# A two-block transformer step on one core: norms by token, paired first units, and constant products between the steps of the norms

**Trace summary.** The page is one execution under the profiler, slowest core; times in us unless marked ns, Lnnn a source line. Parts: engine busy times, 40 slices in busy tenths (PEclk is TensorE's granted clock), DMA queues, the critical chain, the costliest instruction groups (busy, mean ns, idle before and its releaser), DMA issues.

```text
span 1866.4 us, 33557 instructions
## 1 busy us (share of the span) xinstructions
PE 1757.4 (94%) x13960; PEld 1699.9 (91%) x13960; DVE 1259.6 (67%) x1807; ACT 887.4 (48%) x1440; POOL 126.4 (7%) x92
## 2 busy tenths in 40 slices
PE   3799799999979999999999999999699999999997
PEld 3799799999969999999999999999599999998896
DVE  7787789796677767767767756655665565655654
ACT  8444344454445535445445445434443644456542
POOL 0002331023330000000000000000200000000000
PEclk8798899899979999999999999999899999999999
DMA  9897678677916657667667655545245444663331
GB/s 385 285 383 288 229 241 291 223 256 264 312 60 229 223 194 232 219 192 229 221 194 230 218 184 181 188 153 168 68 140 174 146 130 135 221 209 113 108 119 46
DMA packets 102822, 377.13 MB, mean 202 GB/s; under 512 B 11536, under 2 KB 11664, under 8 KB 102544
## 3 DMA queue, kind: packets, MB, share of 16 engines
q1 hardware_dynamic: 102672, 374.99, 60.0%
HBM read 372.85 MB, written 2.10 MB: 201 GB/s over the span
## 4 chain that ended last, share of the span: by engine, by line
PE 47%; issue 45%; DVE 4%; ACT 2%; POOL 1%; DMA 0%; SPq 0%; ACTq 0%; DVEq 0%; POOLq 0%
PE ps L560 12%; PE ps L561 11%; PE ps L562 11%; PE ps L638 3%; PE ps L598 1%; PE ps L672 1%; ACT masks L1123 1%; PE ps L657 1%; PE ps L591 1%; PE ps L680 1%; DVE ada_acc L1417 1%; POOL probs L1957 1%; PE ps L622 1%; DVE probs L1458 0%; DVE rstd L1446 0%
## 5 line engine op out<-in xcount | busy, mean ns | idle before, releaser
L560 PE MATMUL ps<-h_hi,w_hi 128*128 128x256 f32 x3264 | 952.4, 292 | 19.4 <-DVE h_lo L1469 10.0
L561 PE MATMUL ps<-h_lo,w_hi 128*128 128x256 f32 x3264 | 929.9, 285 | 0.0
L562 PE MATMUL ps<-h_hi,w_lo 128*128 128x256 f32 x3264 | 929.4, 285 | 0.0
L1402 DVE TENSOR_TENSOR w_lo<-raw,w_hi 128x1024 fp32r<-128x1024 f32 x481 | 592.1, 1232 | 330.0 <-ACT w_hi L1020 327.7
L1020 ACT ACTIVATE w_hi<-raw 128x1024 fp32r<-128x1024 f32 x512 | 540.2, 1057 | 423.6 <-PE ps L562 418.6
L560 PEld LDWEIGHTS ps<-h_hi,w_hi 128*128 128x128 f32 x3264 | 631.8, 194 | 30.7 <-issue 22.2
L561 PEld LDWEIGHTS ps<-h_lo,w_hi 128*128 128x128 f32 x3264 | 632.9, 194 | 1.8
L562 PEld LDWEIGHTS ps<-h_hi,w_lo 128*128 128x128 f32 x3264 | 632.5, 194 | 0.0
L1417 DVE SCALAR_TENSOR_TENSOR ada_acc<-raw,c_act,ada_acc 128x1024 f32<-128x1024 f32 x180 | 232.8, 1312 | 2.5 <-DMA raw<-in_ada 2.3
L560 PE MATMUL ps<-g_hi,w_hi 128*128 128x256 f32 x704 | 201.2, 286 | 3.7 <-DVE g_lo L1747 3.7
L562 PE MATMUL ps<-g_hi,w_lo 128*128 128x256 f32 x704 | 199.0, 283 | 0.0
(11 more groups left out here) (206 smaller groups left out, 1327.1 us busy)
## 6 DMA issues: line engine op xcount, KB each, us to landing
raw<-in_weights SPq DMA_DIRECT2D x512, 512.0 KB, 4.2
raw<-in_ada SPq DMA_DIRECT2D x192, 512.0 KB, 4.9
x<-in_x SPq DMA_DIRECT2D x1, 2048.0 KB, 17.5
out_y<-x SPq DMA_DIRECT2D x4, 512.0 KB, 2.6
consts<-in_consts SPq DMA_DIRECT2D x1, 863.5 KB, 5.9
params<-in_params SPq DMA_DIRECT2D x1, 593.5 KB, 4.2
probs<-in_pos_q SPq DMA_DIRECT2D x1, 128.0 KB, 2.2
probs<-in_pos_k SPq DMA_DIRECT2D x1, 32.0 KB, 1.9
```

The source lines that it names most:

```text
L560: nc.tensor.matmul(out, wh, hi[:, k, :], start=start, stop=False)
L561: nc.tensor.matmul(out, wh, lo[:, k, :], start=False, stop=False)
L562: last = nc.tensor.matmul(out, wl, hi[:, k, :], start=False, stop=stop)
L1402: V.tensor_tensor(w_lo[:, h % W_SLOTS, :], raw[:, raw_slot("w", h), :], w_hi[:, h % W_SLOTS, :].bitcast(F32), ALU.subtract).then_inc(lo_dv ...
```

**Old kernel.**

| | us |
|---|---|
| median of three runs | 1862.68 |
| the profiled execution, its own time | 1868.41 |
| its span | 1866.4 |
| TensorE busy (matmul) | 1757.4 (94% of the span) |
| VectorE busy | 1259.6 (67%) |
| ScalarE busy | 887.4 (48%) |
| GpSimd busy | 126.4 (7%) |

**Reference program.**

```python
def first_block(x, c, ...):
    mod = silu(c) @ ada_w + ada_b
    sh_a, sc_a, g_a, sh_f, sc_f, g_f = jnp.split(mod, 6, axis=-1)
    h = modulate(rms_norm(x, attn_pre_norm), sh_a, sc_a)   # h * (1 + scale) + shift
    y = hybrid_mixer(h, ...)                # w_in, latent norms q and kv, attention, w_o
    x = x + g_a * rms_norm(y, attn_post_norm)
    h = modulate(rms_norm(x, ffn_pre_norm), sh_f, sc_f)
    y = conv_geglu_ffn(h, w_up, conv_w, conv_b, w_down)
    return x + g_f * rms_norm(y, ffn_post_norm)

def second_block(x, ...):
    h = rmsnorm(x, norm_g)
    ...                                     # h @ w_in_2, three attentions, gates
    x = x + concat([y_a, y_b]) @ w_out_2
    return rmsnorm(x, final_g)
```

**Change tried.** The y and x norms between the parts are taken by token. `token_sums` uses the squares as the stationary operand and one column of ones, so that the sums of 128 tokens come out one to a partition, 128x2 in all for mean, root (with the epsilon as its bias) and reciprocal, and `widen` multiplies a broadcast column with the identity to spread the result over 128x256 in PSUM. ScalarE scales y by its column (`weigh`), and VectorE multiplies and adds in chunks of four or two tiles; GpSimd no longer takes part. `paired_units` runs the first two units of the feed-forward part and of the second block together, tile by tile of h, in two banks; their weights are stored interleaved. `keep_going` is a product of the matrix of ones with itself, in fours, into a bank that is not read; it stands between the last modulation items of the start and between the steps of the norms. The modulation items of the first slabs are ordered by kind, one `mod_sum` of each pair is done earlier, part of the parameters and constants (about 1.33 of 1.49 MB) is loaded later, the angles are made later, and the latent norms stand a few units earlier. The last output is stored in five parts.

```diff
-STEPS = sorted({f - 1 for f in UNIT_FIRST[1:]} | set(range(TILES - 1, UNIT_FIRST[-1], TILES)))
+PAIRED = (U_FF, U_IN2)
+STEPS = sorted({f - 1 for f in UNIT_FIRST[1:]} | {UNIT_FIRST[u + 2] - 2 for u in PAIRED}
+               | set(range(TILES - 1, UNIT_FIRST[-1], TILES)))
 STEP_AT = {t: n + 1 for n, t in enumerate(STEPS)}
 def unit_step(u):
-    return STEP_AT[UNIT_FIRST[u + 1] - 1]
...
 ADA_ORDER = [1, 0, 2, 4, 3, 5]
-ADA = ([(v, b, k) for b in range(2) for k in range(KT) for v in (SC_A, SH_A)]
+ADA = ([(v, b, k) for b in range(2) for v in (SC_A, SH_A) for k in range(KT)]
        + [(v, b, k) for v in (G_A, SC_F, SH_F, G_F) for k in range(KT) for b in range(2)])
...
-        SCALED = dict(y1=0, y2=16)
+        CHUNKS = [(0, 4), (4, 8), (8, 12), (12, 14), (14, 16)]
+        SCALED = dict(y1=0, y2=len(CHUNKS))
+        TOKEN = dict(y1=0, x1=1, y2=2, x2=3, x3=4)
+        WIDE_BANK = dict(y1=5, x1=3, y2=2, x2=3, x3=2)
...
+        def wide(stage):
+            return ps[:, WIDE_BANK[stage], 0:S]
...
-            sp.dma_start(params[:, :], A["params"]).then_inc(inputs_loaded[0], 16)
-            sp.dma_start(consts[:, :], A["consts"]).then_inc(inputs_loaded[3], 16)
-            for n in range(RAW_SLOTS):
+            sp.dma_start(params[:, 0:PARAMS_FIRST], A["params"][:, 0:PARAMS_FIRST]).then_inc(inputs_loaded[0], 16)
+            sp.dma_start(consts[:, 0:CONSTS_FIRST], A["consts"][:, 0:CONSTS_FIRST]).then_inc(inputs_loaded[3], 16)
+            for n in range(2 * RAW_SLOTS):
...
-            for n in range(RAW_SLOTS, len(LOADS)):
+            late = LOAD_AT["w", H_IN_B + 4]
+            for n in range(2 * RAW_SLOTS, late):
...
+            sp.dma_start(params[:, PARAMS_FIRST:N_PARAMS], A["params"][:, PARAMS_FIRST:N_PARAMS]
+                         ).then_inc(inputs_loaded[5], 16)
+            sp.dma_start(consts[:, CONSTS_FIRST:N_CONSTS], A["consts"][:, CONSTS_FIRST:N_CONSTS]
+                         ).then_inc(inputs_loaded[6], 16)
+            for n in range(late, len(LOADS)):
+                load(n)
...
+            def token_sums(stage, k):
+                pe.wait_ge(sq_ready, k + (SQ[stage] + 1))
+                for a in range(2):
+                    last = nc.tensor.matmul(ps[:, NORM_BANK[stage], KT * a + k:KT * a + k + 1],
+                                            squares_in(SQ[stage] + k)[:, a * P:a * P + P], mean_mat[:, 0:1],
+                                            start=True, stop=True)
+                last.then_inc(sq_used, 1)
+            def keep_going(n):
+                for _ in range(n):
+                    nc.tensor.matmul(ps[:, TRANS, 0:P], mean_mat[:, :], mean_mat[:, :], start=True, stop=True)
+            def token_sums_paced(stage):
+                keep_going(4)
+                for k in range(KT):
+                    token_sums(stage, k)
+                    if k in (3, 7, 11, 13):
+                        keep_going(4)
+                keep_going(4)
+            def widen(stage):
+                pe.wait_ge(rstd_ready, NORM[stage] + 1)
+                for a in range(2):
+                    last = nc.tensor.matmul(ps[:, WIDE_BANK[stage], a * P:a * P + P],
+                                            token_r[:, TOKEN[stage], a:a + 1].broadcast_to([P, P]), con("ident"),
+                                            start=True, stop=True)
+                last.then_inc(wide_ready, 1)
+            def paired_units(u, stage):
+                bank_free(u)
+                bank_free(u + 1)
+                for k in range(KT):
+                    for f in range(2):
+                        t = UNIT_FIRST[u] + 2 * k + f
+                        if t % TILES == 0:
+                            pe.wait_ge(*lo_done(t // TILES))
+                        if f == 0:
+                            pe.wait_ge(h_ready, HN[stage] + k + 1)
+                        product(t, ps[:, BANK[u + f], 0:S], k, h_hi, h_lo, k == 0, k == KT - 1)
...
             bias_sums(3)
             pe.wait_ge(bias_ready, 6)
             mean_square("x0", KT)
+            mod_sum(0)
+            for i in range(SLAB + 16, SLAB + 24):
+                pe.wait_ge(ada_used, i + 1)
+                keep_going(4)
             pe.wait_ge(bias_ready, 8)
-            mod_sum(0)
             mod_sum(1)
             for j in range(N_IN):
                 unit(U_IN + j, range(SLAB), h_hi, h_lo, (h_ready, HN["x0"], SLAB) if j == 0 else None)
-            mod_sum(2)
+                if j == 20:
+                    mod_sum(2)
             mod_sum(3)
             def diff(a):
                 if a is None:
...
                 before = U_IN_B + j
-                if j == 9:
+                if j == 6:
                     mean_square("q", 4)
+                elif j == 8:
                     mean_square("kv", 2)
-                elif j == 12:
-                    pe.wait_ge(tok_copied, 1)
+                elif j == 9:
+                    pe.wait_ge(mean_ready, NORM["q"] + 1)
+                    pe.wait_ge(unit_evac, U_IN_B + KR + 1)
+                    pe.wait_ge(inputs_loaded[6], 16)
                     rotate(0, 5, proj1, KR, "swap32", 1)
                 if j >= 10 and j % 3 == 1:
                     h = (j - 10) // 3
                     pe.wait_ge(unit_evac, before)
-                    if h == 0:
-                        pe.wait_ge(mean_ready, NORM["kv"] + 1)
-                    elif h == 1:
-                        pe.wait_ge(rot_used, 1)
+                    pe.wait_ge(rot_used, 1)
...
             for j in range(KT):
                 unit(U_O_B + j, range(HEADS), h_hi, h_lo, (out_free, HEADS, HEADS) if j == 0 else None)
                 if j:
-                    sum_square("y1", j - 1, SQ["y1"] + j - 1, first=j == 1)
-            sum_square("y1", KT - 1, SQ["y1"] + KT - 1, last=True)
+                    token_sums("y1", j - 1)
+            token_sums("y1", KT - 1)
+            keep_going(4)
+            widen("y1")
             mod_sum(6)
-            mean_square("x1", KT)
+            token_sums_paced("x1")
+            widen("x1")
             def down_first(u, g0):
...
             for g in range(FF_FULL):
                 u = U_FF + FF_UNITS * g
-                for j in range(2 * FF_GROUP):
-                    unit(u + j, range(KT), h_hi, h_lo, (h_ready, HN["x1"], KT) if g == 0 and j == 0 else None)
+                if g == 0:
+                    paired_units(u, "x1")
+                for j in range(0 if g else 2, 2 * FF_GROUP):
+                    unit(u + j, range(KT), h_hi, h_lo)
                 u = u + 2 * FF_GROUP
                 down_first(u, FF_GROUP * g)
                 for j in range(2, KT):
...
             for j in range(KT):
                 unit(U_FFL + 2 * FF_LAST + j, range(FF_LAST), g_hi, g_lo)
                 if j >= 4:
-                    sum_square("y2", j - 4, SQ["y2"] + j - 4, first=j == 4)
-            mean_square("y2", KT, KT - 4)
-            mean_square("x2", KT)
+                    token_sums("y2", j - 4)
+            for k in range(KT - 4, KT):
+                token_sums("y2", k)
+            keep_going(4)
+            widen("y2")
+            keep_going(8)
+            token_sums_paced("x2")
+            widen("x2")
+            pe.wait_ge(consts_cast, 2)
             def compress(c):
                 w = c // 4
...
                 n = NORM[stage]
                 act.wait_ge(mean_ready, n + 1)
                 nc.scalar.activation(rstd[:, n % 2, :], rstd[:, n % 2, :], ACT.Sqrt).then_inc(root_ready, 1)
+            def token_root(stage):
+                act.wait_ge(mean_ready, NORM[stage] + 1)
+                r = token_r[:, TOKEN[stage], :]
+                nc.scalar.activation(r, r, ACT.Sqrt, bias=eps_col[:, 0:1], scale=1.0 / D).then_inc(root_ready, 1)
+            def weigh(k, tiles, col, done):
+                nc.scalar.activation(tiles[:, k, :], tiles[:, k, :], ACT.Identity, scale=col).then_inc(done, 1)
             def h_high(stage, shift=None, tiles=range(KT)):
                 for k in tiles:
...
                 hi(H_O_B + j + 4)
                 square("y1", j, SQ["y1"] + j, y[:, j, :], (unit_evac, lambda k: U_O_B + k + 1))
-            root("y1")
+                weigh(j, y, scale_cols[:, 1, j:j + 1], y_scaled)
+            token_root("y1")
+            act.wait_ge(inputs_loaded[5], 16)
+            act.wait_ge(inputs_loaded[6], 16)
+            nc.scalar.activation(ident_bf[:, :], con("ident"), ACT.Copy).then_inc(consts_cast, 1)
+            nc.scalar.activation(masks_bf[:, :, :].rearrange("p a b -> p (a b)"), con("causal", 0, 2 * P), ACT.Copy
+                                 ).then_inc(consts_cast, 1)
             squares("x1", KT, lambda k: x[:, k, :], (x_ready, lambda k: XN["y1"] + k + 1))
-            root("x1")
+            token_root("x1")
...
                 dve.wait_ge(root_ready, n + 1)
                 V.reciprocal(rstd[:, n % 2, :], rstd[:, n % 2, :]).then_inc(rstd_ready, 1)
-            def modulate(stage, scale, shift=None, first=0, end=KT):
```

(188 more changed lines are left out.)

92 lines of the change are left out of this document (36 added, 56 removed).

**Effect.** New time over old: 0.9979, so close to no change.

The changed kernel takes 1861.29 us in the median of 12 runs (1859.76 to 1864.16), the kernel before 1864.62 us in 12 runs beside them. The ratio is 0.9979 with a 95% interval of 0.9969 to 0.9988: faster by 0.2%, some 3 us, where 40 were forecast.

A forecast was written before the change was run, and what follows sets the result against it. TensorE, busy 94% of the span, was taken as the bound, so only shortening its stretches without work, the start or the end helps. Savings summed to 45 us, less 5 us, giving 1823 us, range 1806 to 1842.

The forecast's parts named there:

- together 15 us: Attention-to-FFN boundary: wide passes 5.5 us, smaller reciprocals, means and roots 3.5, moved split 1.2, paired units about 5.
- 14 for the other: FFN-to-second-block boundary: the same chain of norms as at attention-to-FFN, forecast to save 14 us.
- 5 us off in all: Deducted from the 45 us sum for constant products in the way or not holding the clock, and slower chain-sharing engines.
- The wide passes: Norms at the attention-to-FFN boundary: eight wide VectorE passes, about 10 us, replace 15.5 us of GpSimd-paced tiles; 5.5 saved.
- The 3.5 us for reciprocals, means and roots: Attention-to-FFN norms: reciprocals, mean and root shrink from 128x256 to 128x2; 3.5 us saved after the new widening product.
- The split moved behind the last add: Attention-to-FFN boundary: moving the split behind the last add was to give 1.2 us.
- 8 us for the first slab: Start: half the modulation sums before the wait, the rest perhaps at full clock, 1.3 MB less loaded first; 8 us.
- 4 for the second: Second slab: forecast to gain about 4 us.
- 2 for the latent norms: Latent norms: forecast to gain 2 us.
- The paired units: After the norms, h arrives at some 0.8 us a tile, a unit wants 0.36; pairing two fills gaps, about 5 us.
- The end: Last norm: the end also loses the large reciprocal, mean and root, forecast to save 2.5 us.
- The strongest way to the other side: Norms: some 100 constant products queue ahead of sums and widening, PSUM passes at half speed, heads gain nothing: 1870 us.

**Why the prediction missed, and where it held.**

Forecast were 1823 us (1806 to 1842), 40 us less than before; measured were 1861.3 us, 3 less.

The main cause: in the two places where norms stand between the parts, TensorE became the slowest engine of the chain. VectorE was through with x at 515.7 us and then waited 19.4 us for TensorE's sums of squares, where the kernel before waits 1.9. Summing the squares of a tile by token takes four passes, each with a weight load and one streamed column. With a modulation sum ahead of them and groups of constant products between them, TensorE was busy without a gap from 506 to 536 us at a granted clock of 0.50 (1.2 GHz), 0.85 us a tile and 1.7 us a group of four. With the sums made 128 columns wide and the constant products left out the kernel took 1838.5 us, 23 less than the change: the stage from attention to the feed-forward part went from 37.3 to 24.0 us and the one into the second block from 32.8 to 23.4. Columns alone (products kept) gave 18.5 us, leaving out the products alone 9.8. With x1 and x2 summed as in the kernel before, 256 columns of squares streaming, and no constant products in the norms, the kernel took 1842.7 us.

The failed step is the sum "together 15 us" for the stage from attention to the feed-forward part, and 14 for the other. It priced the steps on VectorE, GpSimd and ScalarE and put TensorE's sums of squares at nothing, with 5 us off in all for constant products and for the slower of two engines in a chain. Measured: 10.8 and 5.1 us longer. The two stages in steps, in us, each step read from the start times in the timelines:

| | before | changed | wide sums, no constant products |
|---|---|---|---|
| y1: last add to the first pass that scales y | 4.98 | 4.73 | 4.74 |
| scaling y and adding to x | 15.73 | 9.29 | 9.29 |
| x done to the mean of x1 (TensorE's sums) | 1.92 | 19.42 | 7.26 |
| mean of x1 to the first low part of h | 3.88 | 3.88 | 2.67 |
| y2: last add to the first pass that scales y | 6.26 | 7.71 | 7.06 |
| scaling y and adding to x | 15.74 | 9.28 | 9.29 |
| x done to the mean of x2 (TensorE's sums) | 1.87 | 11.85 | 4.37 |
| mean of x2 to the first low part of h | 3.88 | 3.95 | 2.67 |

The wide passes were right: 6.4 us saved each time, where 5.5 were forecast. The 3.5 us for reciprocals, means and roots, less the widening product, were too much: the reciprocal fell from 1.75 to 0.17 us, but the widening product took 1.06 to 1.22 us in these norms, and the steps around the mean, root and reciprocal gained 0.25 us in the first stage and lost 1.5 in the second. The split moved behind the last add was there, but earlier: the last add of y1 starts 0.7 us after the start of attention's last product, where it was 2.6. So this gain of 1.9 us counts in the stage up to the last add. And the waits for TensorE, 1.9 us each before, became 19.4 and 11.9.

Repairing TensorE's part does not bring the forecast back. The best variant gained 26 us. TensorE is late in it as well, by 7.3 and 4.4 us; in the first stage the modulation sum stands ahead of the sums of squares, and whether moving it would give these us was not tested.

The trap is in the clock. Products of one streamed column kept TensorE busy for 5.00 of 5.00 us, window after window, and the granted clock stayed at 0.50 for 30 us; as many passes with 128 columns had it at 1.00 from 520 us. The kernel before, whose sums stream 256 columns, had 1.00 in 530 to 536 us in spite of gaps (3.82 us busy of 6.00). The Trainium skill, TensorE: Matmul & The Clock Gate, section What's actually happening, says that the default state is throttled and that activity releases the throttle. The traces agree on the two levels, 0.50 and 1.00; but the 30 us above were busy throughout in the profile, and the clock stayed at 0.50.

The constant products: they raised the clock where TensorE had nothing else in hand. At the start, in the wait for modulation items, the clock stayed at 1.00 and the second modulation sum took 1.84 us instead of 3.54; without these products alone the kernel took 1863.0 us, 1.7 more, a difference within the intervals, and the first product of the slab started only 0.1 us later. Between the steps of the norms they stood in the queue of the engine that set the pace. With wide sums leaving them out gave another 4.2 us by the medians.

The start: 8 us for the first slab, 4 for the second and 2 for the latent norms were forecast, 14 in sum, and 13.8 were measured at the end of attention. That the sums agree is luck. The changed kernel was 7.4 us ahead at the first product and 8.0 at the second slab, so the second slab gave 0.6 and not 4. It was 16.8 ahead at the latent norms (220 us), where 2 us more were forecast, and lost five of that again by the end of attention, 11.9 at its last product. The split moved behind the last add gives the other 1.9 us, and the forecast had counted it elsewhere. No run takes these parts one by one.

The paired units: 5 us were forecast for each of two pairs. Counted from the first low part of h, the third unit began after 14.9 us instead of 17.8 in the feed-forward part and after 13.4 instead of 16.9 in the second block, 3.0 and 3.5 us sooner, with the first part of each pair at a clock of 0.50. With wide sums ahead (constant products kept) it was 13.7 and 12.3 us. No run leaves out the pairing alone. The second block as a whole gained only 1.7 us, as the changed kernel has a stretch at a lower clock in it (0.66 in 1678 to 1683 us); what brought that is open.

The end: 2.5 us were forecast and 0.9 measured. The last norm's smaller mean and reciprocal were paid back by the new scaling on ScalarE, which stands ahead of its table load (the root waits for that load), and by the widening product. From the last add (1852.44 before, 1847.62 after) to the first output pass it was 4.5 us before and 4.5 us after. The timeline of after:

```profile
1848.46 0.49 ACT L1132 ACTIVATE x<-x,params 128x256 f32<-128x256 f32 x1
...
1848.97 1.28 ACT L1128 ACT_TABLE_LOAD   x1
...
1850.59 0.17 DVE L1551 RECIPROCAL token_r<-token_r 128x2 f32<-128x2 f32 x1 [1.15 <-ACT token_r L1128]
...
1850.81 1.22 PE L654 MATMUL ps<-consts,token_r 128*128 128x128 f32 x4 [1.60 <-DVE token_r L1551]
1852.13 4.68 DVE L2066 TENSOR_TENSOR x<-x,ps 128x1024 f32<-128x1024 f32 x5 [1.37 <-PE ps L654]
```

and of before:

```profile
1855.13 1.75 DVE L1446 RECIPROCAL rstd<-rstd 128x256 f32<-128x256 f32 x1 [0.55 <-ACT rstd L1041]
1856.92 6.42 DVE L1935 SCALAR_TENSOR_TENSOR x<-x,params,rstd 128x256 f32<-128x256 f32 x16
```

The gain is in the output passes, 4.68 us instead of 6.42. The strongest way to the other side named in the forecast, with a chance of 3% for a slower kernel, was right in one part: constant products that queue ahead of sums and widening cost 9.8 us. The one-column sums themselves, the larger part, it did not name. Its half-speed passes over PSUM did not come; they ran at 1.2 us for 128x1024, as over SBUF.

**What to carry to other kernels.**

When a chain through four engines is shortened on three of them, price the fourth at the clock that it will have there. Sums with the data as the stationary operand and one streamed column cost a weight load a pass, and nearly all of them ran at half the clock here; stream more columns, which cost no more passes (16 passes of 128 columns took 3.62 us at a clock of 0.50, 16 of one column 3.41), or keep the wide form. Filler products belong only where TensorE would wait, and here they gave about a microsecond at most even there; in its queue ahead of work that others wait for, they are work.

**What the runs showed of the hardware that was not expected.**

- TensorE at 5.00 of 5.00 us busy (weight loads too) with products of one column in float32 stayed at a granted clock of 0.50 for 30 us; groups of 8 passes of 128 columns between 16 passes of one column did not change that. The modulation sum, 32 passes of one column, took 6.8 us at 0.50.
- 8 passes with constant operands of 128 columns at 1319.7 us and 24 more in a row at 1322.4 were followed by a clock of 1.00 in 1325 to 1330 us; without them it stayed at 0.50. The first four tiles of one-column sums behind them took 1.95 us, 0.49 us each; during the next ones the clock went back to 0.50.
- VectorE's float32 pass of 128x1024 with one operand from PSUM that is broadcast over four tiles took 1.21 us, the same as with both operands in SBUF (1.22 us).
